# One-core hybrid decoder step: input turned by the host, states turned later, and the order of norms and value items

### Which function is being tuned?

```python
# per layer: x = post_norm(x, mixer(x)); x = post_norm(x, moe_ffn(x))
def post_norm(x, f, g, b):
    z = DEEPNORM_ALPHA * x + f
    zc = z - jnp.mean(z, -1, keepdims=True)
    var = jnp.mean(zc * zc, -1, keepdims=True)
    return zc * lax.rsqrt(var + LN_EPS) * g + b

# even mixer: one projection, then two branches and one output projection
proj = x @ w_in
a = exp(log_a); u = sqrt(-expm1(2 * log_a)) * (i * xr)   # RG-LRU gates
h = scan(a, u);  a_out = h * gelu(yg)
out = concat([a_out, attention(q, k, v)]) @ w_out
# states out: last h, last three conv inputs, last K and V rows

# odd mixer: proj = x @ w_in, three dilated attentions merged, @ w_out
# moe_ffn: router, top 8 of 64 SwiGLU experts, one shared expert
```

### What was edited?

- The host also passes the input turned; the kernel loads it into `xT` as its first transfer, and the plain input later. The turning of the input by TensorE and its copies are gone. The warm-up matmuls become 28 where they were 20 and 8, and the parameter transposes (`ev_state_pe`) come behind the first projection tile.
- The turned states get another home in SBUF and another PSUM bank, and are turned behind the whole output projection; ScalarE copies them inside the norm.
- ScalarE computes three of the four LRU roots before its last attention copy.
- After both mixtures of experts, tile 0 is finished by VectorE ahead of tile 1's statistics, and readiness is told for each half of a token tile.
- After the first mixture of experts two value items stand between the turns of the tiles, not one. In the norm after the odd mixer tiles 0 and 1 are turned inside the decode part, and ScalarE copies them before the samples.

```diff
 # transfers (SyncE)
-            sp.dma_start(ident, a["c_square"][:, 0:P]).then_inc(s_ident, 16)
-            xp = a["x_prompt"][0].rearrange("(t p) n -> t p n", p=P)
-            for t in range(2):
-                sp.dma_start(x_tok[:, t, :], xp[t]).then_inc(s_x_rest if t else s_x, 16)
...
+            sp.dma_start(xT[:, :, 0:NT], a["x_turned"]).then_inc(s_xt, 16)
             sp.dma_start(dst[:, :, 0:256], src[:, :, 0:256]).then_inc(s_w_first, 16)
+            sp.dma_start(ident, a["c_square"][:, 0:P]).then_inc(s_ident, 16)
             sp.dma_start(dst[:, :, 256:768], src[:, :, 256:768]).then_inc(s_ring[0][0], 16)
...
             load(0, 1, in_cols(a["w_in_even"][0], 1, EV_COLS))
+            for t in range(2):
+                sp.dma_start(x_tok[:, t, :], xp[t]).then_inc(s_x, 16)
 # TensorE, start
-            keep_busy(pe, 7, 20, warm)
-            pe.wait_ge(s_ident, 16)
-            xt_pe(pe, 0)
-            keep_busy(pe, 7, 8, warm)
-            ev_state_pe(pe)
+            keep_busy(pe, 7, 28, warm)
+            pe.wait_ge(s_xt, 16)
             for k in range(6):
                 ev_tile_pe(pe, k)
+                if k == 0:
+                    pe.wait_ge(s_ident, 16)
+                    ev_state_pe(pe)
 # TensorE, even output projection
             samples(range(4, 8))
-            ev_states_pe(pe)
             tokens(0, range(4))
             samples(range(4)).then_inc(s_f, 1)
             tokens(1, range(4))
+            ev_states_pe(pe)
 # ScalarE, LRU roots
             sinks(1)
+            if L == 0:
+                for j in range(3):
+                    ev_root_act(act, j)
             turned(1)
 # ScalarE, norms
             if turn == 2:
                 root(1)
+                turned(0)
+                turned(1)
             samples_act(act, turn)
             if turn == 2:
-                turned(0)
-                turned(1)
                 root(2)
+                first_part(act, 1, 0)
+                first_part(act, 1, 1)
                 turned(2)
             elif turn:
+                turned(0)
                 root(1)
-                turned(0)
                 root(2)
...
             else:
                 first_part(act, 0, 0)
                 root(2)
+                ev_states_act(act)
                 root(1)
 # VectorE, norms after both mixtures of experts
+            elif turn:
+                root(0)
+                bias(0)
+                statistics(1)
+                gain(1)
+                statistics(2)
+                root(1)
+                bias(1)
 # TensorE, end of a mixture of experts
                     pe.wait_ge(s_yb[L], 4 * n + hf + 1)
-                    ins = pe.matmul(...)
-                ins.then_inc(s_f, 1)
+                    pe.matmul(...).then_inc(s_f, 1)
 # TensorE, turns and fillers after the norms
-        IDLE = {0: (7, (0, 0, 9)), 1: (7, (15, 0, 0)), 2: (7, (0, 0, 27))}
+        IDLE = {0: (7, (0, 0, 9)), 1: (7, (7, 0, 0)), 2: (7, (0, 0, 24))}
             def tile0():
-                v_item_pe(pe, 0, range(4))
+                v_item_pe(pe, 0, range(6))
+            def tile1():
+                v_item_pe(pe, 0, (6, 7)).then_inc(s_op, 1)
+                v_item_pe(pe, 1, (0,))
+            def tile2():
+                v_item_pe(pe, 1, range(1, NC)).then_inc(s_op, 1)
...
             values(1, range(2, 7))
+            xt_pe(pe, 3, range(2))
             outputs_t(pe, 1)
 # host
+    x = _np.concatenate([_np.asarray(inputs[k]).reshape(-1, D) for k in ("x_prompt", "x_sample")])
+    arrays["in_x_turned"] = _np.ascontiguousarray(x.T).reshape(P, NC, NT)
```

More of the change, by code:

```diff
@@ L63 @@
 EV_COLS = 1792
-OUT0 = 16 * 8
+OUT0 = 16 * 4
 OUT1 = OUT0 + 16 * 6
@@ L246, in build @@
                      ("wg", (8, P)), ("st", (4, 40)), ("sp", (8, 4)), ("sink", (25,)), ("sm", (8, 16))])
-        EV["st_out"] = EV["st_in"]
+        EV["st_out"] = arena[:, 15676:16188]
         OD, _ = cut([("qk", (2, 3, 4 * NT)), ("v", (3, 3, 512)), ("work", (5380,))])
@@ L294, in build @@
         s_ident = sem("s_ident")
-        s_x_rest = sem("s_x_rest")
+        s_xt = sem("s_xt")
+        s_y = sem("s_y")
         s_w_first = sem("s_w_first")
@@ L332, in build @@
         s_tp_copied = [sem("s_tp_copied_act"), sem("s_tp_copied_dve")]
-        IDLE = {0: (7, (0, 0, 9)), 1: (7, (15, 0, 0)), 2: (7, (0, 0, 27))}
+        IDLE = {0: (7, (0, 0, 9)), 1: (7, (7, 0, 0)), 2: (7, (0, 0, 24))}
         LN_ORDER = ((0, 2, 1), (0, 1, 2), (0, 1, 2), (0, 1, 2))
         def norm_order(turn):
-            return LN_ORDER[turn - 1] if turn else (0, 1, 2)
+            return LN_ORDER[turn - 1]
         warm = mixT[:, 0, 0:P]
@@ L348, in turned_block, with xt_pe @@
         def turned_block(turn, t, hf):
-            if t == 2 and turn:
-                return ps[:, 5 + hf, 0:P].rearrange("p (c t) -> p c t", t=NSA)
+            if t == 2:
+                return ps[:, 4 + hf, 0:P].rearrange("p (c t) -> p c t", t=NSA)
             return ps[:, hf, :].rearrange("p (c t) -> p c t", t=P)[:, :, 0:ROWS[t]]
[L354 to L363, removed]
+        def xt_pe(pe, turn, places=range(3), between={}):
+            for place in places:
+                t = norm_order(turn)[place]
+                bank, counts = IDLE[turn - 1]
+                keep_busy(pe, bank, counts[place])
+                wait_residual(pe, turn - 1, t)
                 for hf in range(2):
-                    n = turn * 3 + place
-                    if n and (t < 2 or turn == 0):
+                    n = (turn - 1) * 3 + place
+                    if n and t < 2:
                         pe.wait_ge(s_tp_copied[hf], n)
@@ L377, in xt_copy @@
             for t in blocks:
-                eng.wait_ge(s_tp, 2 * (turn * 3 + norm_order(turn).index(t)) + hf + 1)
+                eng.wait_ge(s_tp, 2 * ((turn - 1) * 3 + norm_order(turn).index(t)) + hf + 1)
                 m = ROWS[t]
@@ L389, in build @@
         s_rt_ln = sem("s_rt_ln")
-        LN_S = ((3, 15, 9), (3, 7, 13), (3, 7, 15), (3, 7, 13))
-        LN_B = ((6, 18, 13), (9, 15, 18), (9, 12, 18), (9, 15, 18))
+        LN_S = ((3, 15, 9), (3, 9, 13), (3, 7, 15), (3, 9, 13))
+        LN_B = ((6, 18, 13), (6, 15, 18), (9, 12, 18), (6, 15, 18))
         LN_ALL = 18
@@ L399, in ready @@
                 return (1, 3 + hf, 2)[t]
-            return 4 + 3 * (turn - 1) + t + 1
+            if turn == 2:
+                return 9 + t + 1
+            return (4, 12)[turn // 2] + (1 + hf, 3 + hf, 5)[t]
         LN_ALL_ACT = 6
@@ L421, in first_part @@
             rows = slice(0, ROWS[t])
-            if t == 0:
-                act.wait_ge(s_sout, (OUT0, OUT1)[L])
+            if t == 0 and L:
+                act.wait_ge(s_sout, OUT1)
             wait_residual(act, 2 * L, t)
@@ L485, in statistics @@
                 z = x_tok[0:m, t, :]
-                if t == 2:
-                    v.wait_ge(s_fsamp, 4 * (turn + 1))
                 for hf in halves:
+                    if t == 2:
+                        v.wait_ge(s_fsamp, 4 * turn + 2 * hf + 2)
                     v.wait_ge(s_f, ready(turn, t, hf))
@@ L510, in bias @@
                                             in1=gb[0:ROWS[t], 1, :], op0=ALU.mult, op1=ALU.add), False)
+            if turn == 0:
+                v.wait_ge(s_x, 16 * 3)
             statistics(0)
             gain(0)
-            if turn:
+            if turn == 2:
                 statistics(1)
@@ L518, in ln_dve @@
                 gain(1)
[L519 to L528, removed]
+                root(1)
+                bias(1)
+                od_dec_outputs(v, 1)
+                logits_prepare(v)
+                statistics(2)
+                gain(2)
+                root(2)
+                bias(2)
+            elif turn:
[3 more added lines that the diff above has]
+                gain(1)
+                statistics(2)
+                root(1)
+                bias(1)
                 gain(2)
@@ L575, in build @@
         s_sout = sem("s_sout")
+        s_kv_out = sem("s_kv_out")
         TILE_XR, TILE_GEL, EV_TILES = 6, 10, 14
@@ L753, in ev_decay_act, with ev_root_act @@
                            scale=sp[:, 6, j:j + 1]).then_inc(s_lru_act, 1)
+        def ev_root_act(act, j):
+            act.wait_ge(s_arg, j + 1)
+            act.activation(EV["rg"][:, j, :], EV["rg"][:, j, :], ACT.Sqrt).then_inc(s_root, 1)
         def ev_lru_end_act(act):
-            for j in range(LRU_TILES):
-                act.wait_ge(s_arg, j + 1)
-                act.activation(EV["rg"][:, j, :], EV["rg"][:, j, :], ACT.Sqrt).then_inc(s_root, 1)
+            ev_root_act(act, 3)
             for j in range(LRU_TILES):
@@ L761, in ev_lru_end_act, with ev_states_act @@
                 act.activation(EV["gel"][:, j, :], EV["gel"][:, j, :], ACT.Gelu_apprx_tanh).then_inc(s_gate_act, 1)
+        def ev_states_act(act):
             act.wait_ge(s_so, 1)
-            act.activation(EV["st_out"][0:36, :], ps[0:36, 7, :], ACT.Copy).then_inc(s_so_copied, 1)
```

(87 more changed lines are left out.)

### What does the profiler show before the change?

One profiled execution on the slowest core, in us unless ns is written; L12 is line 12 of the kernel. 1 busy time (PEld: TensorE's weight loads), 2 busy tenths in 40 slices (PEclk: granted clock), 3 DMA queues, 4 the chain that ended last, 5 costly groups with the idle time before them and its releaser, 6 DMA issues.

```text
span 1487.4 us, 21046 instructions
## 1 busy us (share of the span) xinstructions
PE 1439.1 (97%) x7682; PEld 755.7 (51%) x7682; DVE 397.1 (27%) x1217; ACT 385.2 (26%) x806; POOL 272.5 (18%) x529
## 2 busy tenths in 40 slices
PE   9889999999999999999999998899999999999996
PEld 7554645355353553536667764645353453535532
DVE  3636711211211112123023223641212112121114
ACT  1243322222222222223012231312222222222223
POOL 0000124224042140100020120034041240422100
PEclk9999999999999999999999999999999999999998
DMA  9991889999999999989859796979999999999991
GB/s 320 333 318 68 348 359 409 428 395 429 393 397 426 395 428 394 396 364 409 303 226 361 288 384 284 382 310 429 410 403 420 393 428 395 395 427 394 429 395 74
DMA packets 62386, 540.64 MB, mean 363 GB/s; under 512 B 8005, under 2 KB 11973, under 8 KB 26756
## 3 DMA queue, kind: packets, MB, share of 16 engines
q1 hardware_dynamic: 60608, 536.68, 90.0%
q0 software_dynamic: 1664, 3.26, 0.6%
q10 hardware_dynamic: 68, 0.08, 0.0%
HBM read 535.56 MB, written 59.58 MB: 400 GB/s over the span
## 4 chain that ended last, share of the span: by engine, by line
PE 88%; DVE 7%; ACT 2%; issue 1%; DMA 1%; POOL 0%; SPq 0%; DVEq 0%; POOLq 0%
PE ps L1569 30%; PE ps L1591 15%; PE ps L1607 9%; PE ps L1535 7%; PE ps L1937 6%; PE ps L599 3%; PE ps L1896 3%; PE ps L1599 2%; PE ps L1552 2%; DMA arena<-in_w_out_odd 1%; PE ps L2093 1%; PE ps L2259 1%; PE ps L346 1%; PE ps L1577 1%; DVE x_tok L493 1%
## 5 line engine op out<-in xcount | busy, mean ns | idle before, releaser
L1569 PE MATMUL ps<-ring,xT 128*64 128x512 f32 x2048 | 450.4, 592 | 0.0
L1569 PEld LDWEIGHTS ps<-ring,xT 128*64 128x64 f32 x2048 | 147.5, 137 | 291.2 <-issue 291.2
L1591 PE MATMUL ps<-ring,arena 128*64 128x512 f32 x1024 | 233.8, 598 | 1.3 <-ACT arena L1685 1.3
L1607 PE MATMUL ps<-yy,pgt 128*128 128x512 f32 x496 | 141.9, 415 | 0.0
L1513 POOL TENSOR_TENSOR pm<-arena 128x1152 fp32r<-128x1152 bf16 x14 | 33.1, 2365 | 584.5 <-PE ps L1552 584.5
L1507 POOL TENSOR_SCALAR arena<-arena 128x64 bf16<-128x64 f32 x336 | 139.3, 449 | 2.8 <-POOLq L1503 2.8
L1763 DVE TENSOR_TENSOR yy<-arena,yy 128x512 fp32r<-128x512 f32 x124 | 80.2, 689 | 221.7 <-ACT yy L1697 221.7
L1692 ACT ACTIVATE arena<-ps 128x512 f32<-128x512 f32 x124 | 74.0, 597 | 226.7 <-PE ps L1591 226.7
L1591 PEld LDWEIGHTS ps<-ring,arena 128*64 128x64 f32 x1024 | 67.9, 136 | 113.4 <-issue 110.2
L1535 PE MATMUL ps<-pm,xp 128*128 128x384 f32 x640 | 119.0, 340 | 0.8 <-PE ps L1310 0.8
L1770 DVE SCALAR_TENSOR_TENSOR arena<-arena,ps 128x256 f32<-128x256 f32 x64 | 30.8, 481 | 323.3 <-ACT arena L1701 323.3
(11 more groups left out here) (334 smaller groups left out, 1200.9 us busy)
## 6 DMA issues: line engine op xcount, KB each, us to landing
ring<-in_w_exp SPq DMA_DIRECT2D x128, 2048.0 KB, 11.8
ring<-in_w_exp SPq DMA_DIRECT2D x128, 1024.0 KB, 10.1
out_dil_kv_sample<-in_cache_dil_kv SPq DMA_DIRECT2D x8, 4080.0 KB, 34.3
ring<-in_dec SPq DMA_DIRECT2D x7, 3072.0 KB, 15.8
ring<-in_w_in_odd SPq DMA_DIRECT2D x6, 3072.0 KB, 15.3
out_dil_kv_sample<-in_cache_dil_kv SPq DMA_DIRECT2D x8, 2032.0 KB, 25.9
out_dil_kv_sample<-in_cache_dil_kv SPq DMA_DIRECT2D x8, 496.0 KB, 25.6
ring<-in_w_in_even SPq DMA_DIRECT2D x1, 3072.0 KB, 17.6
```

The lines of the kernel that those rows point to most:

```text
L1569: ins = pe.matmul(ps[64 * u:64 * u + CAP, WORK, :], xT[:, c, first:first + CAP], w[:, c], start=c == 0, stop=c == NC - 1)
L1591: ins = pe.matmul(ps[64 * u:64 * u + CAP, TOK_A + hf, :], MO["hT"][:, j, 64 * u:64 * u + CAP], w[:, j, hf * BANK:(hf + 1) * BANK], start=j ...
L1607: pe.matmul(ps[:, 2 * t + hf, :], pgt[:, q % 2, t * P:(t + 1) * P], yy[:, part, hf * BANK:(hf + 1) * BANK], start=False, stop=False)
```

### How fast was the old version?

| | before |
|---|---|
| median of 3 runs | 1490.56 us (1490.43 to 1491.52) |
| profiled execution, its own time | 1489.25 us |
| its span in the trace | 1487.4 us |
| TensorE busy | 1439.1 us (97%) |
| VectorE busy | 397.1 us (27%) |
| ScalarE busy | 385.2 us (26%) |
| chain that ended last | TensorE 88%, VectorE 7%, ScalarE 2% |
| mean granted TensorE clock | 0.991 of full speed |

### Faster or slower?

Change in run time: -0.91%.

| | before | after |
|---|---|---|
| median | 1491.52 us (5 runs, 1490.43 to 1497.88) | 1478.64 us (5 runs, 1475.66 to 1482.21) |
| ratio after to before | | 0.9909, 95% interval 0.9889 to 0.9929 |
| profiled execution, its own time | 1489.25 us | 1477.6 us |
| its span in the trace | 1487.4 us | 1475.6 us |
| mean granted TensorE clock in it | 0.991 | 0.993 |

What follows compares the result with a forecast made beforehand. TensorE was taken to bound the kernel (97% busy), so only its waits at stage borders could be won. The terms sum to 8.7 us, giving 1481.9; with a little off for new stalls, 1482.5 us, range 1479.5 to 1486.5.

Steps and rivals of the forecast that it cites:

- The norm behind the odd mixer: Third norm: two tiles turn inside a wait of 2.36 us, ScalarE is free for the samples sooner; gain 1.0 us.
- The end of the LRU: Roots sooner, state turn moved behind: last projection half starts at 126.2 instead of 129.9, ScalarE's copy returns 0.2; gain 3.5 us.
- The end of the first mixture of experts: Tile 0's normalisation no longer queues behind tile 1's statistics; value item starts about 1.8 us sooner; gain 1.8 us.
- The last norm's term: Final norm: starts half a tile earlier, less the wait for the root; gain 0.4 us.
- The start: First projection begins near 10.5 us, not 13.67; third tile waits for weights until 15.5 to 16, not 17.7; gain 2.0.
- The rival forecast: Fewer fillers keep TensorE's clock low, a third more time over some 38 us: costs 13 us, ends at 1495; slower 0.02.
- The additional input transfer: The additional 1.2 MB of transfer was to stay off the path.

### Why was the prediction wrong in size?

Forecast were 1482.5 us and a range of 1479.5 to 1486.5, a gain of 8.1 us from the 1490.56 then known; the median is 1478.64, a gain of 13.6 by the ratio. The direction and the place of every gain were right, but one term of the sum left out most of what happens there. The main cause of the gain is that TensorE's waits and the unused matmuls that bridged them (fillers) were taken away at the borders between stages, above all at two: the norm behind the odd mixer and the end of the LRU. With the first of these two parts alone the kernel took 1486.79 us against 1492.13, with the second alone 1486.5.

- **The norm behind the odd mixer: the step that failed.** It was priced at 1.0 us, by the wait of 2.36 us into which two tile turns move and by ScalarE being free sooner. The stretch from the odd output projection to the next expert dispatch went from 70.90 to 65.46 us, 5.44. What was priced came to 0.74: the sample projection starts 0.65 us later behind the two turns, and the norm behind it takes 1.39 less. Three things that the term put at nothing came to 4.94 (2.29, 1.68 and 0.97). The turn of the sample tile was gated by a count of fillers, which in the kernel before ran 2.35 us beyond the moment at which the residual was ready, and in the changed kernel 0.06; with only that count cut from 27 to 15 the turn came 2.30 us sooner. The sample projection ran at the lower clock behind the waits, 3.62 us, and takes 1.94 with work in their place. And the dispatch came another 0.97 us forward behind the router, in all three traces in which ScalarE makes the first parts of the residual ahead of the last copy (27.70 us and 27.71, against 28.65 to 28.67 in the five others); VectorE waited 4.32 us for these parts in the kernel before, but that they are the cause was not tried alone. The other 0.24 us was lost in the output projection's first 16 matmuls, 9.48 us for 9.24.
- **The end of the LRU: right, somewhat small.** 3.5 us were forecast from the wait of 2.64 us and the turn of the states, 1.04, that TensorE makes ahead of the last half of the output projection. That half starts 3.5 us sooner, and the stretch gained 4.30. The rest is the clock: 16 matmuls behind the wait took 8.05 us where the same 16 take 7.13 without it.
- **The end of the first mixture of experts: right.** 1.8 us were forecast, 1.78 measured in the two traces and 1.79 with that part alone. The last norm's term of 0.4 us was 0.2.
- **The start: wrong in a detail, and mostly not kept in the trace.** The third tile was to wait for a 2048 KB piece of weights at 15.5 to 16 us. The piece did land near 15.85, but the third tile comes 8 us after the first, not 4: the 17.7 us of the forecast is where the second tile starts, since a tile is sixteen matmuls of the trace. So nothing waited, and the projection ended 2.74 us sooner, not 2.0. In the attention chain behind it 2.05 us were lost again: 0.43 at the first scores, in both traces with the new start and in none of six with the old one, and about 1.6 at a fall of the granted clock that a trace with the old start shows as well. The kernel before with this part alone gained 1.3 us (0.4 to 2.3) at an equal clock, that is, read from one straight line of time against mean granted clock through all 99 runs.
- **The rival forecast, that fewer fillers would keep the clock low through the projection and the value items,** did not come. The projection's 80 later matmuls took 19.67 us, 0.246 each, as in before (18.70 for 76), and 12 matmuls of the value item took 4.11, no more for each than 8 in 2.82 before. Its price of a third more time is shown by no run: where the clock did fall to its lower level, eight matmuls took 3.64 us for 2.11.
- **The additional input transfer** stayed off TensorE's path, as far as the waits in the traces show. The projection waits for its first weights only, 0.28 us in the changed kernel and 1.70 with the new start alone. The small tables of the attention are issued later, 29.41 us for 25.88, and VectorE waits for them until 35.10, ahead of its first scores; whether this is behind the 0.43 us above is open.

At an equal clock the four parts, each alone, give 1.3, 3.4, 1.9 and 3.8 us, 10.4 together, and the whole change 11.8 (10.4 to 13.2). The rest of the measured 13.6 us goes with a higher mean clock, 0.990 in five runs of the changed kernel and 0.988 in 42 runs of the kernel before, at 1.04 us for each 0.001. That two of the pauses with the falls behind them are gone is part of it; how much is chance of those five runs was not separated.

### What carries over to other kernels?

Where an engine fills a wait with work that nobody uses, compare the end of the filler with the moment at which the awaited result is ready: a count that once was right becomes the gate as soon as something ahead of it moves. Price a pause of TensorE with what comes behind it, since the matmuls after the pause may run at the lower clock (here 3.62 us for 1.94). And count how many instructions make one unit of work before a row's duration is used for it.

### What did the runs show of the hardware?

The granted clock differs from execution to execution of one and the same kernel, and the time with it: the runs of the kernel before at a mean clock of 0.991 took 1489.0 to 1490.1 us, those at 0.984 took 1496.7 to 1499.6. In the traces the clock stands at 1.00 or falls to 0.50. Some falls stand behind pauses: in the kernel before behind the wait of 2.64 us, and behind those of 2.36 us and 0.57 us. A pause does not make it certain: of the five traces with the wait ahead of the state turn, 2.62 or 2.64 us, one has the 16 matmuls behind it at 7.03 us, without a fall. Nor does a fall need one: the kernel before falls near 879 us, where TensorE is recorded as busy for the whole of the 7 us ahead (the first of the windows below), and the changed kernel near 100 us, with the 6 us from 92 to 98 recorded as full. The Trainium skill, "TensorE: Matmul & The Clock Gate", section "What's actually happening", says that the default state is throttled and that activity releases the throttle, at two levels only. The traces agree on the levels: 2 us windows that lie wholly inside a fall read 0.50, as from 76 to 78 us in the changed kernel. The falls out of stretches that are recorded as busy are not explained by it.

The Trainium skill, on the same page, section "Terms", prices such time as its length times the share of pulses that is missing. By that 0.001 of mean clock over 1490 us would be an estimated 1.49 us. The runs differ from it: they show 1.04 us (0.90 to 1.17). One place where a part of the rest may go is seen in the traces: some falls cost nothing. In the kernel before, the windows around the odd mixer's last scores:

```profile
872.00:879.00 7.00, 7.00 (x104) 5.91 (x102) 0.75 (x1) 1.64 (x3) 0.00 (x0) 1.00 1.05 440
879.00:885.00 6.00, 5.56 (x31) 5.01 (x33) 2.27 (x6) 2.10 (x5) 0.00 (x0) 0.52 0.96 405
885.00:893.00 8.00, 7.71 (x58) 1.90 (x58) 0.18 (x1) 0.64 (x2) 0.00 (x0) 0.93 1.05 450
```

The changed kernel has no fall here, and its lead grows from 6.73 us at 867 to 8.62 at 893. But the next matmuls wait for transfers, 2.09 us for cached keys and 3.05 for the output weights, and at the output projection the lead is 6.35. In the eight traces together it is the same: from the issue of one cache transfer (at 856.48 us in the kernel before) to the output projection the three with such a fall take 48.7 to 50.5 us, the five without 49.2 to 50.6. The transfers set the pace in this stretch, and TensorE's clock in it bought nothing.
